# Hybrid attention layer with product-key experts: first expert pass, weight remainders before one-hot tables, scatter products one chunk later

**Profiler page.** How to read it: one execution, slowest core, us unless ns; L and a number is a source line. 1 busy time by engine, 2 the same in 40 slices (tenths; PEclk the granted TensorE clock), 3 DMA queues, 4 the chain that set the end, 5 groups by cost and what they waited for, 6 DMA issues and landing times.

```text
span 1761.0 us, 26216 instructions
## 1 busy us (share of the span) xinstructions
PE 1698.7 (96%) x9663; PEld 1471.6 (84%) x9663; DVE 1377.6 (78%) x2584; ACT 760.1 (43%) x1522; POOL 628.5 (36%) x416
## 2 busy tenths in 40 slices
PE   7999999999999999999999999989999999999996
PEld 7888887799989999999999999966767676766764
DVE  5554455457798989999999998768878868787788
ACT  4243457544444343437788877322222222222222
POOL 1000000000001455552222555645656656656572
PEclk9999999999999999999999999999999999999999
DMA  7323210222236999998887999989999999999995
GB/s 253 107 76 106 63 50 1 92 82 67 72 106 225 358 365 353 352 347 284 277 287 277 369 366 366 396 322 401 390 403 392 402 379 381 398 400 394 401 384 206
DMA packets 157758, 482.15 MB, mean 274 GB/s; under 512 B 16048, under 2 KB 54960, under 8 KB 154560
## 3 DMA queue, kind: packets, MB, share of 16 engines
q1 hardware_dynamic: 100592, 272.51, 42.4%
q0 software_dynamic: 57040, 207.98, 32.0%
HBM read 421.59 MB, written 56.75 MB: 272 GB/s over the span
## 4 chain that ended last, share of the span: by engine, by line
PE 77%; DVE 14%; DMA 5%; ACT 2%; issue 1%; SPq 1%; ACTq 0%; DVEq 0%
PE ps L1148 22%; PE ps L1126 18%; PE ps L705 10%; PE ps L1157 9%; PE ps L1063 6%; PE ps L1114 4%; DVE w_lo L1532 3%; DVE ring L1951 3%; PE ps L867 3%; DMA raw<-w_tiles 3%; DVE hot L1932 1%; DMA g_in<-gates_scattered 1%; PE ps L864 1%; PE ps L778 1%; PE ps L1048 1%
## 5 line engine op out<-in xcount | busy, mean ns | idle before, releaser
L1126 PE MATMUL ps<-md_hi,w_hi 128*128 128x384 f32 x1024 | 356.5, 348 | 22.8 <-DVE w_lo L1532 22.7
L1126 PE MATMUL ps<-md_hi,w_lo 128*128 128x384 f32 x1024 | 344.5, 336 | 0.0
L1126 PE MATMUL ps<-md_lo,w_hi 128*128 128x384 f32 x1024 | 344.5, 336 | 0.0
L685 POOL DMA_INDIRECT ring<-u_rows,idx_a x128 | 198.6, 1552 | 363.6 <-DVE dots L1951 251.4
L685 POOL DMA_INDIRECT ring<-v_rows,idx_a x128 | 213.6, 1668 | 148.6 <-DVE acc L1961 120.4
L1532 DVE TENSOR_TENSOR w_lo<-raw,w_hi 128x1024 fp32r<-128x1024 f32 x176 | 215.0, 1222 | 65.1 <-ACT w_hi L1477 43.3
L1951 DVE CUSTOM_DVE_ANT_0 ring<-ring,x_n 128x1024 f32<-128x1024 f32 x192 | 229.8, 1220 | 9.3 <-DMA ring<-u_rows,idx_b 7.5
L1961 DVE SCALAR_TENSOR_TENSOR acc<-ring,actg,acc 128x1024 f32<-128x1024 f32 x188 | 234.0, 1276 | 0.0
L1126 PEld LDWEIGHTS ps<-md_hi,w_hi 128*128 128x128 f32 x1024 | 193.4, 189 | 30.1 <-DVE w_lo L1532 29.2
L1148 PE MATMUL ps<-w_hi,p_hi 128*128 128x512 f32 x576 | 193.2, 417 | 5.5 <-DVE w_lo L2000 5.4
L1126 PEld LDWEIGHTS ps<-md_lo,w_hi 128*128 128x128 f32 x1024 | 193.5, 189 | 0.0
(11 more groups left out here) (281 smaller groups left out, 3292.6 us busy)
## 6 DMA issues: line engine op xcount, KB each, us to landing
raw<-w_tiles SPq DMA_DIRECT2D x176, 512.0 KB, 5.9
v_buf<-v_rows SPq DMA_DIRECT2D x128, 512.0 KB, 12.3
gates_scattered<-g_st SPq DMA_DIRECT2D x24, 1024.0 KB, 6.7
activated<-act_st SPq DMA_DIRECT2D x112, 192.0 KB, 4.5
g_in<-gates_scattered SPq DMA_DIRECT2D x28, 768.0 KB, 17.1
act_in<-activated SPq DMA_DIRECT2D x28, 768.0 KB, 13.0
xh<-x_t SPq DMA_DIRECT2D x16, 296.0 KB, 5.0
kv_t<-qkv SPq DMA_DIRECT2D x12, 296.0 KB, 4.5
```

Of the source, the lines that this page charges most:

```text
L685: pool.indirect_dma_start(ring[slot][:], None, u_rows if table == "u" else v_rows, bass.IndirectOffsetOnAxis(ap=idx, axis=0)).then_inc(gat ...
L1126: mm = nc.tensor.matmul(ps[:, slot, 0:ND], w[:, slot, kc, :], x[:, kc, :], start=(kc == 0 and j == 0), stop=(kc == KC - 1 and j == 2))
```

**Old kernel.**

- median of three runs: 1765.21 us
- the profiled execution, its own time: 1762.81 us
- its span in the trace: 1761.0 us
- TensorE matmul busy: 1698.7 us, 96%
- VectorE busy: 1377.6 us, 78%
- ScalarE busy: 760.1 us, 43%
- GpSimd busy: 628.5 us, 36%
- TensorE at line 1126 waiting for VectorE's `w_lo` of line 1532, whole pass: 22.7 us in 16 waits, longest 4.3 us
- TensorE's first and last matmul of line 1126: 511.5 us and 1171.1 us

**Task.**

```
def peer_block(xb, w_q, sub_keys, u, v):
    q = (xb @ w_q).reshape(tb, PEER_HEADS, 2, D_KEY // 2)
    s = einsum('thpc,pnc->thpn', q, sub_keys)
    s_top, i_top = top_k(s, 16)
    cand_s = s_top[:, :, 0, :, None] + s_top[:, :, 1, None, :]
    cand_i = i_top[:, :, 0, :, None] * N_KEYS + i_top[:, :, 1, None, :]
    best_s, best_j = top_k(cand_s.reshape(tb, PEER_HEADS, 256), 16)
    expert = take_along_axis(cand_i, best_j)
    gate = softmax(best_s)
    pre = einsum('thkd,td->thk', u[expert], xb)
    act = gelu(pre) * gate
    return einsum('thk,thkd->td', act, v[expert])
```

**Patch.** Five moves; no operation is added or dropped. VectorE makes the remainder of the next tile at the head of its step, ahead of the one-hot tables. The remainder of the second tile goes ahead of the last top-8 selections of the query stage. TensorE's two scatter products of a tile come after chunks 2 and 5, where they came after 1 and 4. The exponentials and sums of the gates of the first routed block come a tile later. The expert numbers of the two gathered blocks are computed a tile earlier or more, ahead of the gates' subtraction.

```diff
@@ TensorE, first expert pass
-                    if kc == 1 and now:
+                    if kc == 2 and now:
                         scatter(now[0])
-                    if kc == 4 and now:
+                    if kc == 5 and now:
                         scatter(now[1])
@@ ScalarE
-                    if i == GATE_TILE[s] + (s != RT_A):
+                    if i == GATE_TILE[s] + 1:
                         exponents(s)
@@ VectorE, end of the query stage
+            lo_part(B_U + 1, 1, raw_u[1])
             dve.wait_ge(sc_taken, N_PQ)
             select([(s, N_PQ - 1) for s in EARLY])
@@ VectorE, gates_below (moved there from the end of gates_of)
+                if s in (RT_A, RT_B):
+                    nc.vector.scalar_tensor_tensor(idx_b[:] if s == RT_B else idx_a[:], routed[:, s, 0, 0:n], float(P),
+                                                   routed[:, s, 1, 0:n], MULT, ADD).then_inc(idx_ready, 1)
@@ VectorE, first expert pass
             for i in range(N_EXP):
+                if 1 <= i < N_EXP - 1:
+                    lo_part(B_U + i + 1, (i + 1) % 2, raw_u[(i + 1) % RAW_SLOTS])
                 for g in groups_of(i, 0):
                     one_hot(g)
-                if i + 1 < N_EXP:
-                    lo_part(B_U + i + 1, (i + 1) % 2, raw_u[(i + 1) % RAW_SLOTS])
                 for s in range(5):
-                    if i == GATE_TILE[s] + 1 + (s != RT_A):
+                    if i == GATE_TILE[s] + 2:
                         gates_of(s)
```

More of the change, by code:

```diff
@@ L1920, in gates_of @@
                    MULT).then_inc(gt_ready, 1)
-                if s in (RT_A, RT_B):
-                    nc.vector.scalar_tensor_tensor(idx_b[:] if s == RT_B else idx_a[:], routed[:, s, 0, 0:n], float(P),
-                                                   routed[:, s, 1, 0:n], MULT, ADD).then_inc(idx_ready, 1)
             def one_hot(g):
```

**Estimate beforehand.** TensorE bounds most of tiles 64 to 111 before, a 7.34 us VectorE-ScalarE ring after. 1765 + 56 (ring) + 5 (long routing) - 5 (start and last tiles) = 1821 us, 8 chances in 10 between 1793 and 1845.

**Outcome.** New time over old: 1.0281, so slower.

The changed kernel took 1815.92 us (median of 4 runs, 1814.32 to 1818.6), the kernel before 1765.06 us (median of 4 runs): a ratio of 1.0281, 95% interval 1.0264 to 1.0298, so 51 us slower. The profiled span went from 1761.0 to 1812.5 us, 51.5 us more, while the number of instructions of each engine stayed the same.

The account below looks back on a forecast made before the run.

Parts of the forecast that it names:

- The mechanism: Tiles 64 to 111: tables stand behind a remainder awaiting ScalarE's cast, and ScalarE next scales those tables; 56 us more.
- The turn: One round of cast, remainder, first table, scaling, gates and GELU in tiles 64 to 111, start to start: 7.34 us.
- the taking of the gates: ScalarE's part of each round between scaling the tables and the GELU, tiles 64 to 111: 1.11 us.
- The stretch of before: Tiles 64 to 111 in the kernel before, about 800 to 1096 us, bounded mostly by TensorE: 296 us.
- The long steps: Steps in tiles 64 to 111 in which VectorE's routing runs long: perhaps 5 us more.
- The gain at the start: Start of the first expert pass: second tile's remainder no longer waits behind selections, giving back about 3 us.
- The gain in the last tiles: In the last tiles, perhaps 2 us given back.
- The later scatter products: TensorE's scatter products in the expert pass only keep it from waiting sooner for tables; no time counted.
- The way not to be slower: ScalarE's overlap keeps each round within 6 us, removing only TensorE's remainder waits: 1753 us; faster by over 0.3%, chance 0.06.

**Why the prediction was right.**

The main cause of the 51 us is that the remainder of the next tile went ahead of the one-hot tables on VectorE. That order closed a ring between VectorE and ScalarE in tiles 64 to 111, of 7.15 us a turn, where a step of the kernel before took 6.04 us. Three runs show it. With that order alone put into the kernel before it took 1815.89 us in one run, as long as with the whole change (1815.92 us). With only that order put back in the changed kernel it took 1764.29 us, the time of before. With the order kept, but ScalarE's copy of the gates moved out of the ring into the time in which it waited for tables, it took 1779.31 us.

- **The mechanism**, a ring of waits between VectorE and ScalarE, was right: a remainder that waits for ScalarE's cast, tables behind it, and ScalarE scaling those tables before its next cast. The trace shows each link, and ScalarE waits for tables in all 48 steps (116.2 us, 22.4 us before).
- **The turn** was put at 7.34 us and is 7.15 us. The term that was off is the taking of the gates, 1.11 us forecast and 0.94 us measured. In the row that it came from, the GELU behind the copy seems to have waited a little for TensorE to end its tile; in the ring that tile has long ended, and the GELU follows at once. Over 48 turns this made the forecast 9 us too long.
- **The stretch of before** was put at 296 us by windows from 800 to 1096 us. The tables ran from 800.4 to 1085.6 us: 6.04 us a step, 290 us for 48. This error made the forecast loss 6 us smaller, and set off part of the one above; that is luck.
- **The long steps** were put at 5 us, all of it VectorE's routing. From the first table to the last step's first, 47 steps took 3 us more than 47 turns of 7.15 us, and most of this is something that the forecast did not have: in two steps of 8.57 us ScalarE loads a function table for 1.28 us ahead of its GELU, inside the ring (2.8 us). Four steps of 7.42 or 7.43 us, in which VectorE works without a gap, give 1.1 us. The first step, with no gates to take yet, is 6.18 us and takes 1.0 us off. Together the stretch of the tables grew by 54.8 us, for 56 + 5 forecast.
- **The gain at the start** of the pass, put at 3 us, is there and hardly lasts. From 505 to 561 us TensorE's matmuls waited 2.1 us for remainders, where it was 5.2 us, though the pass itself began 0.9 us later (512.4 us, not 511.5 us). From 561 to 800 us VectorE was busy for 226.6 of the 239 us, and it began the step of tile 64 at 799.84 us, where it was 800.38 us. With the order put back this step began 1.3 us early, and yet all the other moves together gave a ratio of 0.9989 (0.9973 to 1.0004).
- **The gain in the last tiles**, put at 2 us, is not shown. From the last table to the last matmul of the pass it is 3.3 us less, but from TensorE's last product of tables it is 2.0 us more (77.4 us, where it was 75.4 us): the products only follow their tables sooner (4.8 us, where it was 10.1 us).
- **The later scatter products** were said not to bound anything, and don't: with the order alone the products stood a chunk earlier, TensorE waited 41.6 us for scaled tables, not 28.3 us, and the time was the same.
- **The way not to be slower**, that ScalarE's work overlaps so far that a turn stays within 6 us, did not come about. The making of the second table lies beside the scaling of the first, which the forecast had counted in; otherwise no part of the turn overlaps another beyond the 0.1 us by which one instruction runs into the next.

**What to carry to other kernels.**

When an operation moves within an in-order engine, write down for one step what it waits for and what then waits behind it, on every engine, until the list comes back to its start. The sum of that ring, start to start, is a lower bound of the step, whatever the busy shares say: here 7.15 us while the fullest engine had 10% to spare. Work that needs nothing from the other engine in that step (here the tables) belongs ahead of the operation that waits for it: with that order put back the loss was gone. A ring that must stay is shortened by moving work into the time in which an engine waits, but what is left of it still counts: with ScalarE's copy of the gates moved, the ring took 6.20 us, where a step bound by TensorE took 6.00 us, and 14 us of the loss stayed.

**What the runs showed of the hardware.**

Nothing in the hardware's behaviour was unexpected: the same instructions kept their durations (tables 1218 and 1217 ns, casts of 1.04 us), and the granted clock from 900 to 1000 us was 1.00 (full speed) before and after, so that the loss there is waiting alone. One cost that is easy to leave out of such a sum: where ScalarE goes from the exponentials to the GELU it loads a function table for 1.28 us, and inside the ring that load made two turns 8.57 us long, not 7.15 us. Also, a matmul busy share of 100% does not show that TensorE sets the pace: with ScalarE's copy of the gates moved it was 100% from 1000 to 1100 us with 647 matmuls, where the kernel before did 665 at the same share; the weight loads' busy time (95.83 and 100.00 us) told the two apart. What surprises is how regular such a ring is: with the order alone changed, four casts in a row started 7.15, 7.14 and 7.15 us apart.
